# Router products one block later in the output phase of a decoder block, and both routing steps in one unit of the attention phase

### What is the reference?

```
x = x + g1 * (merged @ w_o)
h = rms_norm(x, norm2_g) * (1.0 + sc2) + sh2
lg = h @ w_rg + b_rg                                  # 4 groups
g_idx = argmax(lg);  p_g = softmax(lg)[g_idx]
le = (h @ w_re + b_re).reshape(T, 4, 8)[g_idx]        # 8 experts of that group
top_p, top_i = top_k(softmax(le), 2)
weights = p_g * top_p / sum(top_p)
order = argsort(expert_id)                            # rows by expert, padded to 128
y = (silu(xb @ w_gate[e]) * (xb @ w_up[e])) @ w_down[e]
```

### What does the change do?

In the output phase the router product of a block is issued one block later, behind the transposes of the block after it. Two products of a stage (its third and fourth block) instead of one thereby fall in the next attention phase, in units 0 and 1; `gating_a` moves from unit 0 to unit 1, straight ahead of `gating_b`. ScalarE's list and GpSimd's are as they were.

```diff
 # TensorE, attention phase
                             gate(s, 2 * u + 1)
-                            if u == 0 and s > 0:
-                                logits(4 * s - 1)
+                            if u < 2 and s > 0:
+                                logits(4 * s - 2 + u)
                             p_transposes(g)
                             if u >= 1:
                                 values(g - 1)
 # TensorE, output phase
                         if nxt:
                             spatial(s + 1, b)
-                        if s >= 0 and b >= 1:
-                            logits(4 * s + b - 1)
+                        if s >= 0 and b >= 2:
+                            logits(4 * s + b - 2)
                 x1_transposes(4 * NST - 1)
+                logits(4 * NST - 2)
                 logits(4 * NST - 1)
 # VectorE, attention phase
                             if u < 7:
                                 ttr(g + 1)
-                            if u == 0 and s > 0:
-                                logit(4 * s - 1)
+                            if u < 2 and s > 0:
+                                logit(4 * s - 2 + u)
                             if u >= 1:
                                 ya(g - 1)
                             if u in (3, 5, 7):
                                 yat(4 * s + (u - 3) // 2)
-                            if u == 0 and s > 0:
+                            if u == 1 and s > 0:
                                 gating_a(s - 1)
-                            if u == 1 and s > 0:
                                 gating_b(s - 1)
 # VectorE, output phase
                             mean2(4 * s + b)
-                            if b >= 1:
-                                logit(4 * s + b - 1)
+                            if b >= 2:
+                                logit(4 * s + b - 2)
                 x1t(4 * NST - 1)
+                logit(4 * NST - 2)
                 logit(4 * NST - 1)
```

### Where does the old version spend its time?

How to read it: one execution, slowest core, us unless ns; L and a number is a source line. 1 busy time by engine, 2 the same in 40 slices (tenths; PEclk the granted TensorE clock), 3 DMA queues, 4 the chain that set the end, 5 groups by cost and what they waited for, 6 DMA issues and landing times. The chain is left out here.

```text
span 2144.3 us, 30778 instructions; the slowest of 8 cores (2051.4 to 2144.3 us)
## 1 busy us (share of the span) xinstructions
PE 1608.1 (75%) x9613; PEld 813.2 (38%) x9613; DVE 1201.8 (56%) x2928; ACT 630.7 (29%) x1137; POOL 639.7 (30%) x671
## 2 busy tenths in 40 slices
PE   1538887878889888798887440678999799799443
PEld 1214353433444445344453130334545355355110
DVE  6885554564555645556365221346766566577376
ACT  2116154361552634526334010111111111111132
POOL 3040202222112221121111113223554445353484
PEclk9959989999999998999998765889999999999655
DMA  9989959689496794976949816997789976965899
GB/s 178 204 169 120 141 152 99 115 147 92 119 107 112 125 110 113 123 106 122 90 107 114 124 50 158 252 266 202 219 269 242 284 215 179 263 179 172 260 312 334
DMA packets 98087, 361.71 MB, mean 169 GB/s; under 512 B 32361, under 2 KB 33897, under 8 KB 86920
## 3 DMA queue, kind: packets, MB, share of 16 engines
q0 software_dynamic: 51840, 233.70, 62.3%
q1 hardware_dynamic: 46088, 126.04, 18.5%
HBM read 677.41 MB, written 135.59 MB: 379 GB/s over the span
## 5 line engine op out<-in xcount | busy, mean ns | idle before, releaser
L428 PE MATMUL bank<-ht,win 128*128 128x512 bf16 x1600 | 416.9, 409 | 41.4 <-DVE bias L906 21.8
L1560 PE MATMUL bank<-wgu,xtt 128*128 128x512 bf16 x1520 | 375.9, 392 | 13.3 <-DVE xtt L1651 7.9
L1651 DVE TENSOR_SCALAR xtt<-bank,a,sh 128x128 bf16<-128x128 bf16 x760 | 200.3, 335 | 226.8 <-PE bank L1548 206.0
L428 PEld LDWEIGHTS bank<-ht,win 128*128 128x128 bf16 x1600 | 156.4, 104 | 244.5 <-issue 113.3
L1560 PEld LDWEIGHTS bank<-wgu,xtt 128*128 128x128 bf16 x1520 | 148.5, 101 | 183.8 <-issue 37.5
L1628 ACT ACTIVATE sg<-bank 128x512 f32<-128x512 f32 x95 | 56.7, 597 | 535.7 <-PE bank L1560 438.9
L1490 POOL DMA_INDIRECT wdn<-w_dn,idxw x95 | 95.2, 1002 | 304.4 <-PE bank L1580 288.1
L1580 PE MATMUL bank<-wdn,hidt 128*128 128x512 bf16 x760 | 180.7, 381 | 5.0 <-DVE yo L1725 3.6
L1266 POOL TENSOR_TENSOR sga<-pts 128x512 bf16<-128x512 f32 x64 | 86.2, 1347 | 310.6 <-DVE pts L1020 308.1
L461 PE MATMUL bank<-wow,sga 128*128 128x512 bf16 x512 | 137.4, 430 | 29.0 <-DVE qt L928 24.5
L1725 DVE SCALAR_TENSOR_TENSOR yo<-bank,wsl,g2r 128x512 bf16<-128x512 f32 x190 | 135.6, 745 | 7.7 <-PE bank L1580 6.1
(11 more groups left out here) (252 smaller groups left out, 2411.0 us busy)
## 6 DMA issues: line engine op xcount, KB each, us to landing
wgub<-w_gu POOLq DMA_DIRECT2D x32, 2048.0 KB, 50.5
yss<-yo SPq DMA_DIRECT2D x95, 256.0 KB
xh<-x SPq DMA_DIRECT2D x32, 512.0 KB, 54.5
xt<-x SPq DMA_DIRECT2D x32, 512.0 KB, 6.3
x1s<-xt SPq DMA_DIRECT2D x32, 512.0 KB, 3.6
wgu<-x1s SPq DMA_DIRECT2D x32, 512.0 KB, 12.0
out<-wgu SPq DMA_DIRECT2D x32, 512.0 KB, 22.1
xt<-w_ada POOLq DMA_DIRECT2D x16, 512.0 KB, 10.7
```

What stands on the lines that cost most here:

```text
L428: m = e.e.matmul(out=bk[:, :], lhsT=WIN[:, kc, col:col + 128], rhs=HT[:, kc, :], start=(kc == 0), stop=(kc == 7))
L1560: m = e.e.matmul(out=bk[:, :], lhsT=XTt[i % NXT][:, c, :], rhs=WGU[lane][:, c, half * 512:(half + 1) * 512], start=(c == 0), stop=(c == 7))
L1651: e.done(e.e.tensor_scalar(XTt[i % NXT][:, c, :], bank_bf[0][:, c * 128:(c + 1) * 128], A2[:, c:c + 1], SH2[:, c:c + 1], ALU.mult, ALU.add ...
```

### What were the times without the change?

| | |
|---|---|
| median time | 2147.57 us |
| the profiled execution's own time | 2145.87 us |
| its span (slowest core, core 1) | 2144.3 us |
| spans of the 8 cores | 2051.4 to 2144.3 us |
| mean granted TensorE clock, core 1 | 0.878 of full speed |
| PE busy | 1608.1 us (75%) |
| DVE busy | 1201.8 us (56%) |
| ACT busy | 630.7 us (29%) |
| POOL busy | 639.7 us (30%) |

### Did it help?

The kernel now needs 3.5% less time.

The kernel after takes 2075.83 us (median of 5 runs, 2068.26 to 2126.6 us), against 2147.57 us before (median of 5 runs). The ratio is 0.9648 (95% interval 0.9596 to 0.9701): 3.5% faster. The profiled execution of the kernel after took 2087.52 us. In some executions of every kernel here one die ran at a lower clock or one core was late; ratios leave those out, no ratio is given for the first four experiments because none of the seven runs of the kernel before beside them was free of it, and stages are compared from undisturbed stretches of the traces.

What follows compares the result with a forecast made beforehand. TensorE was taken to set the pace in the output phase. 2147.6 - 42.5 (wait) - 10 (clock) + 12 (hand-offs) gave about 2107 us, raised to 2112 us for other waits; range 2082 to 2142 us.

Steps and rivals of the forecast that it cites:

- The wait, put at 42.5 us: Output phase: TensorE's wait ahead of router products for copies of the transposes, 42.5 us over the kernel, nearly all goes.
- the input ready for some 8 us: Output phase: with the product one block later, its input has been ready for some 8 us.
- The clock, put at a quarter, 10 us: w_o matmuls behind waits lose 1.6 us per block; a quarter over three blocks in eight stages, about 10 us, comes back.
- the stretch stays thin in work: Output phase: reason given for counting only a quarter of the clock loss, about 10 us, as coming back.
- The hand-offs in the second attention unit: Second attention unit, seven stages: gating_a, values and ScalarE's copy wait, costing 1.8 us a stage net, about 12 us.
- The strongest way to the other side: Second attention unit: hand-offs line up to over 8 us a stage and lower the clock; kernel ends near 2165 us.

Runs made afterwards that it cites:

- the first four experiments: Later products alone, 2097.74 us; attention-phase part alone on the kernel before, 2162.31 us; wait put back into the kernel after, 2148.36 us; matmuls in the old kernel's wait, 2103.22 us.

### Why was the prediction wrong?

It gave 2112 us, with 2082 to 2142 us as the range; the kernel takes 2075.83 us. The direction was right, the size was half.

**The main cause.** A router product that follows its own transposes waits for VectorE and ScalarE to copy them, and TensorE's clock falls for that idling. With the products one block later both losses go. With nothing but that wait put back into the changed kernel, the stretch from the first w_o product of a stage to the rank product grew from 44.2 to 51.3 us, against 53.1 us before; with the products one block later in the output phase and nothing of the change in the attention phase it took 43.7 us, the whole gain.

**The wait, put at 42.5 us, with 5 us taken off for waits that would open elsewhere: right.** TensorE's idle time ahead of the router products fell from 42.5 us to under 1 us. It wasn't spread evenly: 8.77 us of it was one wait in the first stage, where ScalarE's copy stood behind a step that waited 9.53 us for a DMA, and in the second to seventh stages it was 4.2 us each on average (core 1). In the first stage 3.7 us came back after the change as waits of a w_o product (1.05 us) and of the transposes (2.62 us). The forecast also had the input ready for some 8 us when a later product reads it; in the stage shown it was ready for 3.3 and 5.6 us, which is enough.

```profile
269.39 3.60 PE L591 MATMUL bank<-wra,sgb 128*128 128x36 f32 x16 [8.77 <-ACT sgb L803]
```

**The clock, put at a quarter, 10 us: this is the step that failed.** That waits cost clock was named, but I argued that "the stretch stays thin in work" and that three quarters of the loss would therefore stay. It was the idling that brought the clock down. With 5 to 9 useless matmuls put into each wait of the old kernel and nothing moved, the granted clock of one such stretch rose from 0.88 to 1.00, the 16 w_o matmuls behind a wait went from 5.3 to 3.62 us, and the last rank product started 39 us earlier (1238.0 to 1198.9 us, mean of the cores). In the stretch from the first w_o product to the rank product it is 4.6 us a stage, 32 us in seven; so the term is 32 to 39 us, not 10. The whole of what the w_o groups showed (1.6 us behind each of 24 waits, 39 us) would have been the better guess. The loss could have been read ahead. The timeline of PE in one stage of the old kernel shows, beside the 5.26 us group:

```profile
694.33 5.31 PE L461 MATMUL bank<-wow,sga 128*128 128x512 bf16 x16
...
704.51 3.13 PE L428 MATMUL bank<-ht,win 128*128 128x512 bf16 x8
```

At the full clock these take 3.62 and 1.90 us. With the first w_o group (5.26 against 3.62 us) and the first router product (3.60 against 1.95 us), the four lose 1.69 + 1.23 + 1.64 + 1.65 = 6.2 us in this stage, the router product and the next phase's gate product among them. I priced the w_o groups alone, and a quarter of them.

The Trainium skill, "TensorE: Matmul & The Clock Gate", part 1 ("The HAM clock gate"), says that the throttled clock is the default and that activity releases it. The added matmuls agree: the clock rose to 1.00 with work whose results nobody reads.

**The hand-offs in the second attention unit, put at 1.8 us a stage or 12 us: too high, by a factor of four.** They exist: `values` waits 1.05 us for the last `logit`, and ScalarE stands 4.43 us ahead of gating_a's exponential. With nothing but the last block's product and gating_a moved to the second unit of the old kernel, scores to rank product rose from about 21 to about 23 us, and the whole stretch by 1.0 us on the cores compared and by 2.0 us on the mean of all eight; taken alone, then, 1.8 us was about right. Together with the later products it is less: against a kernel with these alone the move of the last product and gating_a costs 0.4 us a stage (scores to rank product 21.5 against 21.1 us on average), about 3 us. The rank product's wait falls from 1.90 to 0.75 us there. A likely reason is that TensorE has one more product in unit 0 and reaches the hand-offs later; that wasn't tried by itself.

Summed again with the measured sizes, 2147.6 - 42.5 - 32 + 3 = 2076 us, or 2069 us with 39 for the clock, against 2075.83 us measured. The sum closes by adding terms read in different ways (all cores, one core, seven or eight stages), and leaves out the 3.7 us that came back in the first stage, so its last few us prove nothing.

**The strongest way to the other side**, hand-offs of over 8 us a stage and a lower clock behind them, did not come. In small it was there: in three of seven stages on the core read the clock fell behind the 1.05 us wait of `values` (its next 8 gate matmuls took 3.31 to 3.45 us instead of 1.89). That is about 1.5 us each time, 0.6 us a stage, as much as the 0.5 us by which the stretch is longer than with the later products alone (44.2 against 43.7 us).

### What carries over to other kernels?

A short wait of TensorE in the middle of its work can cost twice: once as idle time (4.3 us a stage here), and again as matmuls at the lower clock behind it (4.6 us a stage). Not every wait does: in the changed kernel with the wait put back, a wait of 1.68 us was followed by 16 w_o matmuls in 3.61 us and one of 1.15 us by 16 in 5.31 us. Read the second price from the same group of instructions ahead of the wait and behind it, over every group that follows, before deciding whether a one-place shift of a dependent product is worth it. Where the wait is on the copy of TensorE's own result, issue the consumer one step later; where that can't be done, idle-filling matmuls alone recovered 39 of the 68 us that the change won up to the last rank product.

### What did the runs show that was not expected?

The four cores of one die take 6 to 9 us longer a stage on average, in all kernels read, between the rank product and the next stage's first transposes (before: 36.5 us on the mean of one die, 30.0 us on that of the other). The view of waits of core 1 (us in total, times, longest) shows idle time in that stretch that ends on something outside the core's own records; on core 7 there is none at these lines:

```profile
ACT sgb L702 <- remote: 27.0, 6, 5.3
POOL wgub L1248 <- remote: 13.0, 6, 2.2
```

Which die it is seems to go with the chip: with the products one block later and nothing else changed it was die 0 on one chip (36.5 against 29.9 us) and die 1 on another (38.4 against 29.9 us). In every profiled execution the slowest core lies on it, so the time there is that die's: the mean last rank product of the longer die went from 1260.9 to 1196.1 us with the change, that of the other from 1215.2 to 1144.6 us. What holds these cores was not tried and stays open.
